# Dilated attention mixer: values leave PSUM in one step, are stacked by transfers within SBUF, and all scores run in quarters of the array

### What does this kernel compute?

```python
def dilated_attention_mixer(h, w_qkv, q_gain, k_gain, w_out, rel_bias):
    B, T, _ = h.shape
    qkv = (h @ w_qkv).reshape(B, T, N_GROUPS, 3, N_HEADS, HEAD_DIM)
    outs, lses = [], []
    for g, (window, dilation) in enumerate(DILATION_GROUPS):
        q = rmsnorm_2(qkv[:, :, g, 0].astype(jnp.float32), q_gain[g]) * (HEAD_DIM ** -0.5)
        k = rmsnorm_2(qkv[:, :, g, 1].astype(jnp.float32), k_gain[g])
        v = qkv[:, :, g, 2].astype(jnp.float32)
        bias, in_band = band_bias(rel_bias[:, g * N_HEADS:(g + 1) * N_HEADS], dilation, window // dilation)
        o, lse = dilated_group(q, k, v, bias, in_band, dilation)
        outs.append(o)
        lses.append(lse)
    wts = jax.nn.softmax(jnp.stack(lses), axis=0)
    o = jnp.einsum('gbth,gbthd->bthd', wts, jnp.stack(outs))
    return o.reshape(B, T, N_HEADS * HEAD_DIM).astype(h.dtype) @ w_out
```

### Which lines change?

The values of a tile leave PSUM in one VectorE instruction for all three groups, into `d_vk`, in the partitions in which they lie. Four transfers per block, on SyncE's queue between the loads of weights, then copy the second and third groups from `d_vk` to `d_v12`; the mixing waits for them by the new semaphore `stacked`. The first group's scores, formerly four matmuls over half the rows and all columns of the array, become eight over a quarter of it, like those of the other groups. Both heads' mixed values go to bank 4, in partitions 0 to 63 and 64 to 127, where each head had a bank; so one ScalarE and one VectorE instruction split them, where there were two each. The scores of a block now wait for the copies of the transposed probabilities of the block before. The first H4 of a block moves ahead, H6 moves ahead in the first block and back in the last.

```diff
--- before.py
+++ after.py
@@ -178,22 +178,22 @@
 
 
 
-DIL_PE = {"N1": [(4, 0), (6, 3), (7, 4)], "H1": [(9, 0)], "H4": [(11, 7), (12, 0)], "H6": [(13, 5)]}
+DIL_PE = {"N1": [(4, 0), (6, 3), (7, 4)], "H1": [(9, 0)], "H4": [(11, 4), (12, 0)], "H6": [(13, 5)]}
 
 DIL_ACT = {"Q0": [(1, 1), (3, 1), (4, 1)], "N2": [(4, 0), (5, 1), (7, 1)], "X2": [(9, 0), (9, 0)],
-           "H5": [(10, 0), (10, 0)], "H7": [(14, 0), (14, 0)]}
+           "H5": [(10, 0), (10, 0)], "H7": [(14, 0)]}
 DIL_DVE = {"N0": [(1, 2), (3, 2), (5, 2)], "N3": [(5, 1), (6, 0), (7, 0)], "H2": [(8, 0), (8, 0)],
-           "H3": [(9, 2), (10, 0)], "H8": [(14, 2), (14, 2)]}
-
-
-DIL_FIRST = {"N1": [(6, 1), (7, 3), (8, 4)], "H1": [(9, 5)], "H4": [(12, 0), (12, 0)], "H6": [(13, 2)],
-             "Q0": [(1, 1), (3, 1), (5, 1)], "N2": [(5, 0), (7, 0), (7, 2)], "H7": [(13, 1), (14, 0)],
+           "H3": [(9, 2), (10, 0)], "H8": [(14, 2)]}
+
+
+DIL_FIRST = {"N1": [(6, 1), (7, 3), (8, 4)], "H1": [(9, 5)], "H4": [(12, 0), (12, 0)], "H6": [(12, 7)],
+             "Q0": [(1, 1), (3, 1), (5, 1)], "N2": [(5, 0), (7, 0), (7, 2)], "H7": [(13, 1)],
              "N0": [(2, 2), (3, 2), (6, 1)], "N3": [(5, 2), (7, 0), (7, 0)], "H2": [(8, 1), (9, 0)],
-             "H3": [(9, 1), (9, 2)], "H8": [(13, 2), (14, 1)]}
-DIL_LAST = {"N1": [(4, 1), (6, 0), (7, 1)], "H1": [(8, 2)], "H4": [(8, 20), (8, 22)], "H6": [(8, 22)],
+             "H3": [(9, 1), (9, 2)], "H8": [(13, 2)]}
+DIL_LAST = {"N1": [(4, 1), (6, 0), (7, 1)], "H1": [(8, 2)], "H4": [(8, 20), (8, 22)], "H6": [(8, 25)],
             "Q0": [(1, 1), (2, 2), (5, 1)], "N2": [(2, 0), (4, 0), (6, 0)], "X2": [(8, 0), (8, 0)],
-            "H5": [(10, 2), (10, 2)], "H7": [(10, 2), (10, 2)], "N3": [(3, 1), (5, 1), (7, 0)],
-            "H3": [(8, 0), (9, 0)], "H8": [(9, 2), (9, 2)]}
+            "H5": [(10, 2), (10, 2)], "H7": [(10, 2)], "N3": [(3, 1), (5, 1), (7, 0)], "H3": [(8, 0), (9, 0)],
+            "H8": [(9, 2)]}
 
 DIL_LATE = 3
 DIL_ORDER = ("Q0", "N0", "N1", "N2", "N3", "H1", "H2", "X2", "H3", "H4", "H5", "H6", "H7", "H8")
@@ -427,7 +427,7 @@
 
     + ["cv", "cy", "cyh", "cyl"]
 
-    + ["esq", "esh", "esl", "nmm", "nroot", "nms", "nqk", "turned", "rt", "hsc", "hmax", "hexp", "hnorm", "htr", "hpt", "hmix", "hyh", "hyl"])
+    + ["esq", "esh", "esl", "nmm", "nroot", "nms", "nqk", "turned", "rt", "stacked", "hsc", "hmax", "hexp", "hnorm", "htr", "hpt", "hmix", "hyh", "hyl"])
 
 
 def build(nc, A, out):
@@ -511,7 +511,7 @@
 
             d_rt2 = alloc(region, [P, 2])
 
-            d_v0 = alloc(region, [P, 2, 2, P])
+            d_vk = alloc(region, [P, 2, 2, 3, P])
             d_v12 = alloc(region, [P, 2, 4, P])
             d_sq = alloc(region, [P, 512])
             d_sqh = alloc(region, [P, 2, 512], F32R)
@@ -621,6 +621,22 @@
         @block.sync
         def _(sp):
             w = Waits(sp)
+
+
+
+            dil = next(i for i, st in enumerate(STAGES) if st[0] == DIL)
+            stacked = {}
+            for b in range(KC):
+                made = plan.ahead(plan.through[T0[dil] + NT * b + NT - 1] - 1)
+                stacked[NRAW + max(u for u, n in plan.last.items() if n <= made)] = b
+
+            def stack_values(b):
+                w.wait_ge(S["evac"], T0[dil] + NT * b + NT)
+                for half in range(2):
+                    for g in range(2):
+                        sp.dma_start(d_v12[64 * g:64 * g + 64, b % 2, half:4:2, :],
+                                     d_vk[64 * half:64 * half + 64, b % 2, :, 1 + g, :]).then_inc(S["stacked"], 16)
+
             load_first(sp, 0, 1)
             sp.dma_start(vec[:, :], A["vec"]).then_inc(S["vec"], 16)
             for i in range(1, len(FIRST)):
@@ -635,6 +651,8 @@
                     w.wait_ge(S["lo"], plan.last[u - NRAW] + 1)
                 sp.dma_start(raw[:, u % NRAW, 0:nk, 0:n], wt[r0:r0 + nk * P, col:col + n].rearrange(
                     "(k p) n -> p k n", p=P)).then_inc(S[f"raw{u % NRAW}"], 16)
+                if u in stacked:
+                    stack_values(stacked[u])
             for m in range(KC):
                 w.wait_ge(S["evac"], T0[NS] - KC + m + 1)
                 sp.dma_start(out[m * P:(m + 1) * P, :], h[:, m, META:T]).then_inc(S["out"], 16)
@@ -1039,9 +1057,8 @@
                                        ps[:, base:base + 2, :].rearrange("p j n -> p (j n)")[:, 0:2 * NKEY],
                                        ACT.Copy).then_inc(S["hpt"], 1)
                     elif what == "H7":
-                        rows = slice(64 * (i % 2), 64 * (i % 2) + 64)
                         w.wait_ge(S["hmix"], i // 2 + 1)
-                        act.activation(d_y[rows, i // 2, 0, :], ps[rows, 4 + 2 * (i % 2), 0:SEQ], ACT.Copy).then_inc(S["hyh"], 1)
+                        act.activation(d_y[:, i // 2, 0, :], ps[:, 4, 0:SEQ], ACT.Copy).then_inc(S["hyh"], 1)
 
                 norm(s)
                 for t in range(NT * KC + NT):
@@ -1489,10 +1506,9 @@
                         dve.tensor_scalar(p[:, 0, :], p[:, 0, :], q[:, 6:7], None, ALU.mult)
                         dve.tensor_scalar(p[:, 1, :], p[:, 1, :], q[:, 7:8], None, ALU.mult).then_inc(S["hnorm"], 1)
                     elif what == "H8":
-                        rows = slice(64 * (i % 2), 64 * (i % 2) + 64)
-                        w.wait_ge(S["hyh"], i + 1)
-                        dve.tensor_tensor(d_y[rows, i // 2, 1, :], ps[rows, 4 + 2 * (i % 2), 0:SEQ],
-                                          f32(d_y[rows, i // 2, 0, :]), ALU.subtract).then_inc(S["hyl"], 1)
+                        w.wait_ge(S["hyh"], i // 2 + 1)
+                        dve.tensor_tensor(d_y[:, i // 2, 1, :], ps[:, 4, 0:SEQ], f32(d_y[:, i // 2, 0, :]),
+                                          ALU.subtract).then_inc(S["hyl"], 1)
 
                 norm(s)
                 w.wait_ge(S["rstd"], s + 1)
@@ -1518,14 +1534,8 @@
                             if b >= 2:
                                 w.wait_ge(S["hmix"], b - 1)
                             j = i - NT + 2
-                            dve.tensor_scalar(d_v0[:, b % 2, j, :], src[:, 0:P], d_rt2[:, j:j + 1], None, ALU.mult)
-
-                            for half in range(2):
-                                rows = slice(64 * half, 64 * half + 64)
-                                for g in range(2):
-                                    ins = dve.tensor_scalar(d_v12[64 * g:64 * g + 64, b % 2, 2 * j + half, :],
-                                                            src[rows, P + P * g:2 * P + P * g], d_rt2[rows, j:j + 1], None, ALU.mult)
-                            ins.then_inc(S["evac"], 1)
+                            dve.tensor_scalar(d_vk[:, b % 2, j, :, :].rearrange("p g n -> p (g n)"), src[:, 0:3 * P],
+                                              d_rt2[:, j:j + 1], None, ALU.mult).then_inc(S["evac"], 1)
                     for what, i in at_dve[t, 1]:
                         step(what, i)
                     if t < NT * KC - DIL_LATE:
@@ -1853,15 +1863,19 @@
                         b = i // 2
                         w.wait_ge(S["nqk"], 3 * b + 3)
                         if b:
-                            w.wait_ge(S["hyl"], 2 * b)
+                            w.wait_ge(S["hyl"], b)
+                            w.wait_ge(S["hpt"], 2 * b)
                         else:
                             w.wait_ge(S["rt"], 1)
 
 
                         for j in range(2):
-                            for m in range(2):
-                                q, k = (d_qk[64 * m:64 * m + 64, b % 2, 0, z, :] for z in range(2))
-                                pe.matmul(ps[:, 4 + 2 * m + j, 0:SEQ], q[:, j * P:j * P + P], k, start=True, stop=True)
+                            for half in range(2):
+                                place = slice(64 * (2 * j + half), 64 * (2 * j + half) + 64)
+                                for m in range(2):
+                                    q, k = (d_qk[64 * m:64 * m + 64, b % 2, 0, z, :] for z in range(2))
+                                    pe.matmul(ps[64 * half:64 * half + 64, 4 + 2 * m + j, 0:SEQ], q[:, place], k,
+                                              start=True, stop=True)
                         for j in range(2):
                             for g in (1, 2):
                                 for half in range(2):
@@ -1884,11 +1898,12 @@
                         b = i // 2
                         w.wait_ge(S["hpt"], i + 2)
                         w.wait_ge(S["evac"], T0[s] + NT * b + NT)
-                        heads = [(slice(64 * m, 64 * m + 64), ps[64 * m:64 * m + 64, 4 + 2 * m, 0:SEQ],
+                        w.wait_ge(S["stacked"], 64 * b + 64)
+                        heads = [(slice(64 * m, 64 * m + 64), ps[64 * m:64 * m + 64, 4, 0:SEQ],
                                   d_p[:, m, :, :].rearrange("p j n -> p (j n)")) for m in range(2)]
                         for j in range(2):
                             for dims, o, pT in heads:
```

(4 more changed lines are left out.)

### What did one profiled run look like?

The page is one execution under the profiler, slowest core; times in us unless marked ns, Lnnn a source line. Parts: engine busy times, 40 slices in busy tenths (PEclk is TensorE's granted clock), DMA queues, the critical chain, the costliest instruction groups (busy, mean ns, idle before and its releaser), DMA issues.

```text
span 2199.9 us, 38557 instructions
## 1 busy us (share of the span) xinstructions
PE 2178.9 (99%) x15552; PEld 2045.7 (93%) x15552; DVE 1574.4 (72%) x2656; ACT 1218.6 (55%) x2020; POOL 434.5 (20%) x468
## 2 busy tenths in 40 slices
PE   9999999999999999999999999999999999999999
PEld 9999999999999999888988999889888899998888
DVE  7655867665665686876696687866775789887863
ACT  6444455444544455665565445655655576675652
POOL 1000522420350141231052000420330000000430
PEclk9999999999999999999999999999999999999999
DMA  9645435975785543665465554755555565573653
GB/s 273 209 159 187 151 118 132 238 181 182 195 209 181 173 149 97 192 210 173 154 226 186 186 188 154 229 177 187 192 187 162 145 195 165 156 219 127 222 179 105
DMA packets 424657, 393.25 MB, mean 179 GB/s; under 512 B 16047, under 2 KB 421423, under 8 KB 424480
## 3 DMA queue, kind: packets, MB, share of 16 engines
q1 hardware_dynamic: 411856, 375.01, 54.7%
q0 software_dynamic: 12336, 15.51, 3.5%
q10 hardware_dynamic: 288, 0.27, 0.0%
HBM read 389.20 MB, written 7.41 MB: 180 GB/s over the span
## 4 chain that ended last, share of the span: by engine, by line
PE 85%; DVE 8%; ACT 3%; DMA 2%; issue 1%; SPq 0%; ACTq 0%; DVEq 0%
PE ps L1602 28%; PE ps L1598 25%; PE ps L1600 15%; PE ps L1601 15%; DVE t L1092 2%; DMA t<-attn_w_qkv 2%; DVE t L1526 1%; DVE t L1127 1%; DVE t L1469 1%; DVE t L1465 1%; DVE t L1479 1%; ACT t L812 1%; ACT t L814 1%; ACT t L816 1%; PE ps L1690 0%
## 5 line engine op out<-in xcount | busy, mean ns | idle before, releaser
L1602 PE MATMUL ps<-t 128*128 128x256 f32 (+1 forms) x5504 | 1563.5, 284 | 0.0
L1602 PEld LDWEIGHTS ps<-t 128*128 128x128 f32 x5504 | 1038.8, 189 | 0.1
L1092 DVE TENSOR_TENSOR t<-t 128x1024 fp32r<-128x1024 f32 (+1 forms) x724 | 875.7, 1226 | 178.3 <-ACT t L775 178.0
L1600 PE MATMUL ps<-t 128*128 128x272 f32 (+1 forms) x3084 | 892.0, 289 | 0.6 <-DVE t L1557 0.6
L1601 PE MATMUL ps<-t 128*128 128x272 f32 (+1 forms) x3084 | 883.2, 286 | 0.0
L775 ACT ACTIVATE t<-t 128x1024 fp32r<-128x1024 f32 (+1 forms) x724 | 732.1, 1030 | 266.8 <-PE ps L1602 237.7
L1598 PE MATMUL ps<-t 128*128 128x512 f32 x2420 | 847.4, 394 | 0.0
L1600 PEld LDWEIGHTS ps<-t 128*128 128x128 f32 x3084 | 582.0, 189 | 7.7 <-issue 2.5
L1601 PEld LDWEIGHTS ps<-t 128*128 128x128 f32 x3084 | 584.2, 189 | 0.9
L1598 PEld LDWEIGHTS ps<-t 128*128 128x128 f32 x2420 | 454.4, 188 | 103.7
L715 POOL TENSOR_TENSOR t<-t 128x256 f32<-128x256 f32 x110 | 100.9, 917 | 737.7 <-ACT t L883 737.7
(11 more groups left out here) (193 smaller groups left out, 1537.9 us busy)
## 6 DMA issues: line engine op xcount, KB each, us to landing
t<-ffn_w_in SPq DMA_DIRECT2D x88, 1024.0 KB, 5.4
t<-ffn_w_gate SPq DMA_DIRECT2D x42, 1024.0 KB, 5.5
t<-ffn_w_up SPq DMA_DIRECT2D x42, 1024.0 KB, 7.4
t<-attn_w_qkv SPq DMA_DIRECT2D x72, 512.0 KB, 5.0
t<-ffn_w_down SPq DMA_DIRECT2D x32, 1024.0 KB, 5.3
t<-ffn_w_out SPq DMA_DIRECT2D x32, 1024.0 KB, 5.2
t<-w_in SPq DMA_DIRECT2D x28, 1024.0 KB, 5.0
t<-ffn_w_down SPq DMA_DIRECT2D x16, 768.0 KB, 4.4
```

The costliest lines, as they stand in the source:

```text
L1092: dve.tensor_tensor(wlo[:, plan.place[n], 0:nk, :], raw[:, u % NRAW, 0:nk, half * P:half * P + P], f32(whi[:, plan.place[n], 0:nk, :]), AL ...
L1600: pe.matmul(o, hi, xhi, start=i == 0, stop=False)
L1602: ins = pe.matmul(o, lo, xhi, start=False, stop=i == r.nk - 1)
```

### How fast was the old version?

| what | before |
|---|---|
| median of three runs | 2203.55 us (2203.38 to 2203.67) |
| the profiled execution, its own time | 2201.74 us |
| its span in the profile | 2199.9 us |
| busy over the span: TensorE, VectorE, ScalarE | 99%, 72%, 55% |
| TensorE busy from 1780 to 1970 us (inside the dilated stage) | 188.19 of 190.00 us |
| TensorE busy from 1745 to 1780 us (first block), granted clock | 30.96 of 35.00 us, 0.95 |
| TensorE busy from 1970 to 2000 us (last block), granted clock | 26.18 of 30.00 us, 1.00 |
| TensorE, from start to start of the projection's 128x256 matmuls in a middle block | 0.12 us |
| VectorE busy in the same three stretches | 171.73, 29.56 and 22.35 us |

### Faster or slower?

New time over old: 0.9966, so close to no change.

| what | before | changed |
|---|---|---|
| median of seven runs each | 2202.84 us (2200.49 to 2203.67) | 2195.69 us (2191.83 to 2198.43) |
| ratio to before | | 0.9966, 95% interval 0.9957 to 0.9975 |
| the profiled execution, its own time; span | 2201.74 us; 2199.9 us | 2192.74 us; 2190.8 us |
| TensorE, VectorE busy from 1780 to 1970 us | 188.19, 171.73 of 190 us | 189.07, 159.57 of 190 us |
| granted clock from 1745 to 1780 us | 0.95 | 1.00 |

A forecast was written before the change was run, and what follows sets the result against it. The prediction took TensorE to set the pace, with VectorE's work worth something only where TensorE stands, in the first and last blocks. Gains of 1.2 + 1.5 + 1.2, near 4 us, gave 2199.6 us, from 2195.5 to 2204.5.

The forecast's parts named there:

- That VectorE's work is worth nothing in the middle blocks: Middle blocks of the dilated stage: TensorE never waits for a named releaser, so VectorE's work is worth nothing by itself.
- The size of the relief: VectorE, each block: two evictions of 128x384 at 0.55 us replace two of five pieces at 1.7 us; 2.4 us saved.
- The first block: First block: one eviction stands ahead of the second group's norm; its relief gives 1.2 us, with the clock kept up.
- The last block: Last block: shorter 0.91 us wait at the scores, and later mixing covering its 0.90 us wait; 1.5 us together.
- The scores: First group's scores, each block: quarters keep the streaming time and save one change of shape; 0.15 us, 1.2 us in all.
- The way to the other side: Stacking transfers on the weights' queue delay loads or mixing 1.2 us in each of 8 blocks: about 2209 us; slower, 0.13.

### Why the sum was half of what was measured

The main cause of the 7.5 us (ratio 0.9966) is VectorE's freed time, which was worth much more than forecast. With VectorE's old load put back, and the scores in quarters, the one bank and the new places kept (no transfers), the kernel was only 2.2 us faster than before (ratio 0.9990, 0.9981 to 0.9999); 5.3 us went with the load, and the two intervals do not overlap. The values' one-step eviction alone, in the kernel before, gave 4.2 us (ratio 0.9981, 0.9972 to 0.9990).

- **That VectorE's work is worth nothing in the middle blocks** is the step that failed. The prediction held that TensorE never waits there for a named releaser, and so gave the 2.4 us a block that VectorE saves a price in the first and the last block alone. From scores to scores the six middle stretches took 31.95 to 33.35 us before, 194.2 together, and 188.9 after: 5.3 us less. The scores' own 0.2 us in each block explain 1.2 of them, and 0.8 is the wait at the last block's scores, which the prediction counted. The other 3.3 us it put at nothing. By the starts, 1.9 of them lay ahead of the norms' matmuls. The largest wait there had its releaser in the trace before and was passed over:

```profile
1907.78 0.47 PE L1850 MATMUL ps<-t 128*128 128x512 f32 x1 [1.21 <-DVE t L1127]
```

  Another 0.9 us lay ahead of the scores, 0.15 to 0.2 us in five of the six middle blocks, in no list as idle time, but plain from start to start: 0.36 to 0.42 us where it is 0.21 in the changed kernel. VectorE's timeline of the kernel before shows the releaser, the last step of the norm, ending at 1853.29 us, and the scores starting at 1853.35:

```profile
1852.41 0.88 DVE L1469 SCALAR_TENSOR_TENSOR t<-t 128x256 f32<-128x256 f32 x2
1853.21 0.34 DVE L1521 TENSOR_SCALAR t<-ps,t 128x128 f32<-128x128 f32 x1
1853.47 1.44 DVE L1526 TENSOR_SCALAR t<-ps,t 64x128 f32<-64x128 f32 x4
```

  In the changed kernel this step ends 0.35 to 0.38 us ahead of the scores of these five blocks. With the load put back it ended 0.17 to 0.21 us ahead, still in time: there the gap stayed at 0.21 us and the waits at the norms' matmuls came back (5.5 us over the stage; 5.6 before, 2.4 in the changed kernel). So the gap ahead of the scores is no measure of the load alone. About 0.5 us of the 3.3 lie elsewhere, most of it between the two matmuls of a norm, and were not traced to a releaser.

- **The size of the relief** was nearly right: 2.4 us a block were forecast for the values, and it was 2.25 (0.61 us for the eviction of 128x384, estimated at 0.55, in place of 1.74 us). The Trainium skill, "VectorE: DVE Perf Modes", section on the TRN2 errata, has in its cycle table a fixed number of cycles beside the elements for an instruction from PSUM to SBUF; the rows agree on the fixed part, as three times the elements took 0.61 us instead of 0.346.
- **The first block** was forecast at 1.2 us by one eviction less ahead of the second group's norm. The stretch to its scores shrank by 1.2 us (18.70 to 17.49), at the norms' matmuls; the 2.1 us wait at the scores itself stayed. The next stretch gave 1.2 us more, but by luck: about 1.5 us of it is the granted clock, 1.00 where the profile before had 0.50 from 1757.8 to 1761.2 us, and the first mixing lost 1.4 us by a wait that was not there before. Its earlier place does not explain this, as it waited 1.6 us at its old place too (the changed kernel with a bank for each head and the old places).
- **The last block** was forecast at 1.5 us by the two waits that went: the one at the scores went from 0.91 us to none in the list (0.8 us by the starts, within the last middle stretch), and the mixing, three turns later, waits for nothing instead of 0.90 us. With all else from the last scores to the next stage, 1.8 us less, it was 2.6 us.
- **The scores** were forecast at 0.15 us a block and gave 0.20 (1.69 to 1.49 us), 1.6 us over eight blocks. The Trainium skill, "TensorEngine Tiling (Array Packing)", section on key properties, says that a change of tiling mode drains TensorE. The traces fit that: into the scores it is 0.21 us from start to start where the projection's matmuls follow at 0.12. With the first group's scores back over half the array, the rest of the changed kernel took 2197.4 us, 2.0 more by the ratios, so the quarters were not the main cause.
- **The way to the other side**, transfers that hold the loads or the mixing back by 1.2 us in each block, did not come: in the changed kernel they cost about 1.5 us or nothing (ratio 0.9966 with them, 0.9959 without, intervals that overlap). Beside VectorE's old load they cost about 5.5 us (1.0015 with them, 0.9990 without).

The measured 2195.69 us lies just inside the range that the prediction gave (2195.5 to 2204.5); nothing in its sum stood for the 3.3 us.

The parts do not add up evenly. With the five pieces back, but the low part of the output still in one instruction (0.42 us a block less than before) and no transfers, the kernel lost only 2.4 of its 7.5 us; 0.53 us a block more of VectorE's work took another 2.9. The intervals of these two runs overlap a little (0.9967 to 0.9986, 0.9981 to 0.9999), so it is likely and not shown that the last part of the load costs the most. What exactly the transfers delay beside a loaded VectorE was not settled. From 1780 to 1970 us ScalarE's waits for weights were up to 3.7 us in the run with them and 1.5 us without, but 2.4 us in the kernel before, which has no transfers, and no run changed the loads alone. The trace with them is also of the slowest of its eleven executions (2210.67 us), and in it the granted clock was about 0.50 in three stretches of this stage, from 1761.9, 1778.9 and 1980.3 us, each at a wait of over 2 us (2.12, 2.37 and 2.16). If each cost the 1.5 us of the one in the trace before, an estimate, the clock is a good part of the difference in these two traces, as without the transfers it was 1.00 all through the stage.

### What carries over to other kernels?

An engine that is 99% busy can still be paced by another: read the interval from one recurring landmark to the next, block by block, and compare starts with the unhindered spacing; uneven intervals (31.95 to 33.35 us here, 31.37 to 31.51 after the change) are a sign of waits, even where no idle time is drawn. Look which way the waits between two engines point: a helper that hardly ever waits for the main engine (0.2 us of 190 here) has little slack, and time taken from it can be worth something. When two parts relieve the same engine, undoing one alone can show too little (2.4 us here, where the full load took 5.3); put the load back in full, and without the side effects of the change.

### What did the runs show that was not expected?

- Transfers of 4 x 64 KB a block on the queue of the weights cost about 5.5 us over eight blocks beside a loaded VectorE (1.0015 against 0.9990), and about 1.5 us or nothing beside a relieved one (0.9966 against 0.9959, intervals that overlap).
- Eight matmuls over a quarter of the array took 0.91 us to the start of the next shape, where four over half of it took 1.06 to 1.07 us: twice the instructions, and less time.
- The stacking transfers took 4.6 us in the median to land in the changed kernel. With the values' new way alone, where the last block's mixing stands three turns earlier, that was 1.41 us too late.
- After waits of nearly the same length at the first scores, 2.12 us before and 2.14 us after, the granted clock fell to 0.50 in one trace and stayed at 1.00 in the other.
